# Expert stage of a diffusion step: the finished rows leave inside the next item, a pass opens with a one-column Silu, and GpSimd takes unit 8's low part

**Trace summary.** One profiled execution on the slowest core, in us unless ns is written; L12 is line 12 of the kernel. 1 busy time (PEld: TensorE's weight loads), 2 busy tenths in 40 slices (PEclk: granted clock), 3 DMA queues, 4 the chain that ended last, 5 costly groups with the idle time before them and its releaser, 6 DMA issues.

```text
span 2525.8 us, 45078 instructions
## 1 busy us (share of the span) xinstructions
PE 2202.3 (87%) x17758; PEld 2009.7 (80%) x17758; DVE 1189.6 (47%) x1476; ACT 924.3 (37%) x1179; POOL 888.5 (35%) x389
## 2 busy tenths in 40 slices
PE   5999879888888669999999699596999999999992
PEld 3999867777777669999999699595788778877881
DVE  5000055555554142111121503416888788887886
ACT  3000134444444121100110200003777777777773
POOL 3656122333333526655564266422111121112111
PEclk8999789999999889999999899896999999999996
DMA  6334233333331112222222122215999999999995
GB/s 230 109 126 168 71 118 117 126 123 110 113 124 45 56 33 83 77 65 67 83 79 62 35 83 66 78 47 187 349 353 363 362 348 355 369 363 348 356 364 227
DMA packets 293495, 431.90 MB, mean 171 GB/s; under 512 B 15825, under 2 KB 192074, under 8 KB 293322
## 3 DMA queue, kind: packets, MB, share of 16 engines
q1 hardware_dynamic: 264682, 380.28, 43.4%
q10 hardware_dynamic: 25104, 36.96, 4.3%
q0 software_dynamic: 3600, 13.11, 1.4%
HBM read 406.11 MB, written 27.85 MB: 172 GB/s over the span
## 4 chain that ended last, share of the span: by engine, by line
PE 72%; DVE 9%; issue 8%; ACT 5%; POOL 4%; DMA 1%; DVEq 0%; SPq 0%; POOLq 0%; ACTq 0%
PE psum L695 37%; PE psum L1076 13%; PE psum L1095 7%; PE psum L841 6%; POOL m_lo L459 2%; DVE cy L1733 1%; PE psum L715 1%; ACT m_hi L1534 1%; PE psum L1135 1%; PE psum L816 1%; ACT ojunk L1269 1%; DVE hp L1611 1%; PE psum L1042 1%; DVE qf L1733 1%; DVE a_lo L1618 1%
## 5 line engine op out<-in xcount | busy, mean ns | idle before, releaser
L459 DVE TENSOR_TENSOR m_lo<-m_raw,m_hi 128x2048 fp32r<-128x2048 f32 (+2 forms) x240 | 532.1, 2250 | 114.1 <-ACT m_hi L1534 112.9
L1534 ACT ACTIVATE m_hi<-m_raw 128x2048 fp32r<-128x2048 f32 (+1 forms) x254 | 444.0, 1769 | 63.9 <-PE psum L1076 46.5
L695 PE MATMUL psum<-a_hi,w_hi 128*128 128x320 f32 x1728 | 402.4, 315 | 60.9 <-DVE a_lo L1618 29.1
L517 POOL TENSOR_TENSOR w_hi<-raw,zero 128x2048 fp32r<-128x2048 f32 (+2 forms) x68 | 248.7, 3657 | 509.4 <-PE psum L695 397.7
L695 PE MATMUL psum<-a_lo,w_hi 128*128 128x320 f32 x1728 | 399.0, 313 | 0.0
L695 PE MATMUL psum<-a_hi,w_lo 128*128 128x320 f32 x1728 | 398.5, 312 | 0.0
L695 PEld LDWEIGHTS psum<-a_hi,w_hi 128*128 128x128 f32 x1728 | 292.0, 191 | 69.7 <-issue 38.8
L520 POOL TENSOR_TENSOR w_lo<-raw,w_hi 128x2048 fp32r<-128x2048 f32 (+2 forms) x68 | 329.4, 4844 | 5.3
L695 PEld LDWEIGHTS psum<-a_hi,w_lo 128*128 128x128 f32 x1728 | 293.2, 191 | 0.0
L695 PEld LDWEIGHTS psum<-a_lo,w_hi 128*128 128x128 f32 x1728 | 293.1, 191 | 0.0
L459 POOL TENSOR_TENSOR m_lo<-m_raw,m_hi 128x2048 fp32r<-128x2048 f32 x14 | 63.9, 4567 | 580.3 <-ACT m_hi L1534 580.3
(11 more groups left out here) (330 smaller groups left out, 3319.6 us busy)
## 6 DMA issues: line engine op xcount, KB each, us to landing
m_raw<-in_moe_w_dram SPq DMA_DIRECT2D x376, 512.0 KB, 6.2
m_raw<-in_moe_w_dram SPq DMA_DIRECT2D x112, 384.0 KB, 5.4
raw<-in_mod_w_dram SPq DMA_DIRECT2D x40, 1024.0 KB, 5.6
raw<-in_ffn_w_dram SPq DMA_DIRECT2D x44, 512.0 KB, 4.9
raw<-in_dn_w_in_dram SPq DMA_DIRECT2D x32, 512.0 KB, 4.7
raw<-in_sc_w_in_dram SPq DMA_DIRECT2D x24, 512.0 KB, 4.2
projected<-stage ACTq DMA_DIRECT2D x16, 640.0 KB, 3.1
mod_raw<-in_mod_w_dram SPq DMA_DIRECT2D x8, 1024.0 KB, 13.3
```

The costliest lines, as they stand in the source:

```text
L459: eng.tensor_tensor(m_lo[q][:, 0:n], m_raw[s][:, 0:n], m_hi[q][:, 0:n].bitcast(F32), ALU.subtract)\
L517: pool.tensor_tensor(w_hi[s][:, 0:cols], raw[s][:, 0:cols], zero[:, :].broadcast_to([P, cols]), ALU.add)\
L695: mm = pe.matmul(psum[:, 4 * s + 2 * m + a, 0:HALF], w[:, k, m, :], v[:, k, a * HALF:(a + 1) * HALF], start=(k == 0 and n == 0), stop=(k = ...
L1534: act.activation(m_hi[q][:, 0:n], m_raw[s][:, 0:n], ACT.Copy).then_inc(sem("m_high"), 1)
```

**Starting point.**

- median of three runs: 2528.44 us
- the profiled execution: 2527.64 us
- its span, first to last instruction: 2525.8 us
- TensorE busy: 2202.3 us, 87%
- VectorE, ScalarE, GpSimd busy: 47%, 37%, 35%
- granted TensorE clock, mean: 0.934
- the expert loop, from the first matmul to the last: 1757.72 to 2475.37

**Computes.**

```python
def swiglu(x, w13, w2):
    gate, up = jnp.split(x @ w13, 2, axis=-1)
    return (jax.nn.silu(gate) * up) @ w2

out = jnp.zeros_like(t)
for e in range(N_EXPERTS):
    out = out + gates[:, e:e + 1] * swiglu(t, w13[e], w2[e])
```

**Patch.** The rows of item x - 1 are copied and stored by `rows_out(x)`, which ScalarE runs in step 2 of pass x, ahead of the high part of unit 4, instead of at the end of its own pass; one more call stands behind the loop. So the first pass stores a block of rows that belongs to no item, `routed_rows` grows by one block, and the places in `pos_i` move by 128. A pass of ScalarE begins with a Silu of one column into `m_sg`, from the `spare` tile. GpSimd makes the low part of unit 8 (`BY_POOL`) instead of unit 2, and its gather follows that; VectorE makes unit 2's and leaves out unit 8's; SyncE and TensorE wait on the semaphores accordingly. One of VectorE's two small memsets ahead of the loop goes.

```diff
--- before.py
+++ after.py
@@ -45,6 +45,7 @@
 M_UNITS = N_UP + 6
 M_UNIT = 2048
 M_RAW = 6
+BY_POOL = 8
 MOD_FIRST = 4
 MOD_SLOTS = 6
 MOD_LATE, LATE_PER_HEAD = 40, 5
@@ -68,7 +69,7 @@
     mod_rows_d = nc.dram_tensor("mod_rows", (96, P), F32, kind="Internal").ap()
     alpha_rows_d = nc.dram_tensor("alpha_rows", (32, P), F32, kind="Internal").ap()
     h_d = nc.dram_tensor("h_rows", (T, D), F32, kind="Internal").ap()
-    y_d = nc.dram_tensor("routed_rows", (MAX_ITEMS * P, D), F32, kind="Internal").ap()
+    y_d = nc.dram_tensor("routed_rows", ((MAX_ITEMS + 1) * P, D), F32, kind="Internal").ap()
     ctx = ExitStack()
     with ctx:
         def sb(name, shape, dt=F32, stack=ctx):
@@ -283,13 +284,13 @@
             return M_UNIT if j < M_UNITS - 1 else D
 
         def low_by(j):
-            return "low_pool" if j == 2 else "low_dve"
+            return "low_pool" if j == BY_POOL else "low_dve"
 
         def low_count(x, j):
 
-            if j == 2:
+            if j == BY_POOL:
                 return x + 1
-            return x * (M_UNITS - 1) + (j + 1 if j < 2 else j)
+            return x * (M_UNITS - 1) + (j + 1 if j < BY_POOL else j)
 
 
         block = ctx.enter_context(nc.Block())
@@ -373,8 +374,8 @@
                     sp.wait_ge(sem("split"), i * 2 + (U_DN_IN + s - 1))
                     square_unit(dn_w_in[0], i * 2 + s, s)
 
-            sp.dma_start(y_d[MIN_ITEMS * P:(MIN_ITEMS + 4) * P, :], x_sample[0]).then_inc(sem("y_stored"), 16)
-            sp.dma_start(y_d[(MIN_ITEMS + 4) * P:, :], x_sample[0, 0:(MAX_ITEMS - MIN_ITEMS - 4) * P, :])\
+            sp.dma_start(y_d[(MIN_ITEMS + 1) * P:(MIN_ITEMS + 5) * P, :], x_sample[0]).then_inc(sem("y_stored"), 16)
+            sp.dma_start(y_d[(MIN_ITEMS + 5) * P:, :], x_sample[0, 0:(MAX_ITEMS - MIN_ITEMS - 4) * P, :])\
                 .then_inc(sem("y_stored"), 16)
             sp.wait_ge(sem("split"), U_DN_OUT)
             for q in range(MOD_LATE):
@@ -651,7 +652,7 @@
             n_items = pool.value_load(items[0:1, NI:NI + 1], min_val=1, max_val=MAX_ITEMS)
             with pool.Fori(0, n_items) as x:
                 pool.wait_ge(sem("idx"), x + 2)
-                m_low(pool, x, 2)
+                m_low(pool, x, BY_POOL)
                 gather()
             pool.wait_ge(sem("moe_done"), 2)
             for t in range(TT):
@@ -1538,8 +1539,19 @@
                 act.activation(he_hi[:, 4 * half:4 * half + 4, :].rearrange("p k c -> p (k c)"), psum[:, bank, :], ACT.Copy)\
                     .then_inc(sem("he_hi"), 1)
 
+            def rows_out(x):
+                act.wait_ge(sem("multiplied"), x * M_UNITS + U_MOE)
+                act.wait_ge(sem("y_stored"), x * 16 + 48)
+                act.activation(y_sb[:, :], psum[:, 6:8, :].rearrange("p b c -> p (b c)"), ACT.Copy).then_inc(sem("y_evac"), 1)
+                act.wait_ge(sem("y_evac"), x + 1)
+                act.dma_start(y_d[bass.ds(x * P, P), :], y_sb[:, :]).then_inc(sem("y_stored"), 16)
+
             def routed(x):
+                act.wait_ge(sem("m_prod"), x * 3 + 1)
+                act.activation(m_sg[:, 0:1], spare[:, 0:1], ACT.Silu)
                 for j in range(M_UNITS):
+                    if j == 2:
+                        rows_out(x)
                     if j in (4, 8, 12):
                         c = j // 4 - 1
                         n = M_COLS[c][1]
@@ -1558,11 +1570,6 @@
                         m_high(x, j + 2)
                     else:
                         m_high(x + 1, j + 2 - M_UNITS)
-                act.wait_ge(sem("multiplied"), x * M_UNITS + (U_MOE + M_UNITS))
-                act.wait_ge(sem("y_stored"), x * 16 + 48)
-                act.activation(y_sb[:, :], psum[:, 6:8, :].rearrange("p b c -> p (b c)"), ACT.Copy).then_inc(sem("y_evac"), 1)
-                act.wait_ge(sem("y_evac"), x + 2)
-                act.dma_start(y_d[bass.ds(x * P, P), :], y_sb[:, :]).then_inc(sem("y_stored"), 16)
 
             for t in range(TT):
                 h_out(t)
@@ -1574,7 +1581,8 @@
             turned_in(0, 1, 5)
             with act.Fori(0, n_items) as x:
                 routed(x)
-            act.wait_ge(sem("y_stored"), n_items * 16 + 48)
+            rows_out(n_items)
+            act.wait_ge(sem("y_stored"), n_items * 16 + 64)
             act.activation(ssq[:, 0:1], eps[:, :], ACT.Copy).then_inc(sem("moe_done"), 1)
             for t in range(TT):
                 act.wait_ge(sem(f"y_back{t}"), 32)
@@ -2155,9 +2163,8 @@
             dve.wait_ge(sem("idx_mm"), 1)
             dve.tensor_copy(idx_now[:, :], psum[:, 3, 64:65]).then_inc(sem("idx"), 1)
             step(dve.tensor_copy(idx_all[:, :], psum[:, 3, 64:64 + NI]))
-            step(dve.tensor_copy(pos_i[:, :], pos[:, :]))
-            dve.memset(spare[:, 0:1], 0.0).then_inc(sem("m_prod"), 1)
-            dve.memset(spare[:, 1:2], 0.0).then_inc(sem("y_evac"), 1)
+            step(dve.tensor_scalar(pos_i[:, :], pos[:, :], float(P), None, ALU.add))
+            dve.memset(spare[:, :], 0.0).then_inc(sem("m_prod"), 1)
             n_items = dve.value_load(items[0:1, NI:NI + 1], min_val=1, max_val=MAX_ITEMS)
 
             def turned_low(k, half, bank):
@@ -2188,7 +2195,7 @@
                     if j in (13, 16):
                         turned_low(x + 1, 0 if j == 13 else 1, 5)
                     n_ = (j + 2) % M_UNITS
-                    if n_ != 2:
+                    if n_ != BY_POOL:
                         m_low(dve, x if j + 2 < M_UNITS else x + 1, n_)
 
             m_low(dve, 0, 0)
```

**Outcome.** The edit saved 1.7% of the run time.

The changed kernel takes 2484.4 us, the median of four runs (2484.0 to 2485.98); the kernel before, in runs beside it, 2526.35 (2523.49 to 2529.3). The ratio is 0.9832, with a 95% interval of 0.9819 to 0.9844: 1.7% faster. The profiled execution took 2484.36 us (span 2482.6), against 2527.64 before, a gain of 43.3. By the medians the gain is 2526.35 - 2484.4 = 41.95 us. Lines of the code stand one further down than before up to 1538, the rows' copy and store moved from 1563 and 1565 to 1545 and 1547, and the new Silu is line 1551.

A forecast was written before the change was run, and what follows sets the result against it. TensorE's waits at unit 2 of each expert-stage pass, mostly for GpSimd's low part, were taken to bound the kernel; 38 us from waits plus 6.0 from the clock gave 2528.4 - 44.4 = 2484 us, range 2476 to 2505.

The forecast's parts named there:

- What bounds, and what goes: Expert stage, unit 2: TensorE's late groups lose 3.31 us a pass; without them 50.95 becomes 47.64 us.
- The clock: Four passes at lower granted clock lose 6.0 us; the drops were assumed to go with TensorE's waits.
- ScalarE's boundary: Start of a pass: loop branch 0.42 us, unit 2's high part done at 4.5, due 5.44, so 0.37 goes.
- The table load: ScalarE: of two table loads a pass one goes, off TensorE's path, gaining nothing; a load counts 1.28 us.
- Rival 3: ScalarE: Copy loads a table again behind the one-column Silu; pass 49.1 us, total 2498; chance 5%.
- Rows copied and stored: ScalarE, between high parts of units 3 and 4: costs nothing; held up by over 0.7 us, unit 4 is late.
- Unit 8 on GpSimd: GpSimd's low part takes 3.4 us and costs nothing, margin 0.8; the gather behind it lands by 1947.0, needed at 1949.12.
- The DMA step: Loads in the expert stage: at 377 GB/s a pass is 48.4 us; 48.0 taken, between 47.64 and 48.4.
- Rival 1: The DMA engines bind in the expert stage: pass 49.2 to 49.9 us, total 2500 to 2508; chance 17%.
- The tail: Behind the loop: the last copy of rows stands there as before, costing 0 to 0.4 us.
- The total: Whole kernel: median 2528.4 less a gain of 44.4 gives 2484 us.
- Rival 2: DMA rate fixed and already met: pass stays near 50.95 us, only the clock may gain, 2522 to 2528; chance 2%.

The follow-up runs named there:

- e2: The changed kernel with GpSimd's low part back on unit 2 instead of unit 8; 2506.31 us, ratio 0.9914.
- e5: The changed kernel with GpSimd's low part on unit 10 instead of unit 8, so the gather leaves later; 2549.93 us, ratio 1.0084.
- e3: The changed kernel without the opening one-column Silu; 2478.01 us, ratio 0.9809.
- e4: The changed kernel with rows copied and stored at the end of a pass again, swap and opening Silu kept; 2498.11 us, ratio 0.9868.
- e7: The changed kernel with four more 0.5 MB stores a pass, of rows that nothing reads; profiled execution 2534.45 us.
- e8: The changed kernel without the useless loads of units 2 to 5 behind the last item; 2482.5 us, ratio 0.982.
- e9: The changed kernel run again, unaltered; 2481.45 us, ratio 0.9821 to the kernel before.
- e6: The changed kernel with no low part on GpSimd, VectorE making all 18, and a small new tile; 2477.4 us, ratio 0.9788.
- e11: The changed kernel with one unused tile of 2 columns; 2479.34 us, ratio 0.9816.
- e12: The changed kernel with one unused tile of 16 columns; 2481.87 us, ratio 0.9813.

**Why the prediction was right, and where it was wrong.**

- **What bounds, and what goes.** Right. 0.37 + 2.70 + 0.24 = 3.31 us were to go from a pass; a pass fell from 50.95 to 47.61, by 3.34. Nothing took their place.
- **The clock.** The assumption that the drops go with the waits held: thirteen passes at 1.00. In e2 waits of 1.35 us also leave it at 1.00; in e5, with waits of 3.4, the drops are back. No run changes the clock alone.
- **ScalarE's boundary.** The loop's branch was bounded by 0 and 0.93 and taken at 0.42; it costs nothing that the trace shows. Unit 2's high part ended about 4.1 after the start of unit 0 instead of 4.5, and its low part at 6.3 instead of 6.8. In its new place the rows' copy is followed by ScalarE's next instruction after 0.64 us instead of the 0.93 of the earlier trace rows, so about 0.3 of those stood at the loop's end.
- **The table load.** One of two went, off the path, gaining nothing (e3, e4): right. The 1.38 us drain of the Trainium skill (ScalarE: Activation LUTs, What ACT_TABLE_LOAD costs) isn't in these rows: the load follows the high part after 0.01, and the Silu follows the load after 0.02 (1907.11 + 1.28 = 1908.39, then 1908.41). Rival 3, a reload behind the Silu, didn't happen.
- **Rows copied and stored.** Right: no wait of TensorE at unit 4 or later.
- **Unit 8 on GpSimd.** 3.4 predicted, 3.51 measured; unit 9 on VectorE drawn out, as predicted, to 2.91. But the gather behind it landed 8.8 to 10.0 us after its issue, where 7.0 to 8.9 was taken from the earlier trace rows: beside a fuller DMA queue it takes about 1.4 longer (e2 against before). Issued at 1929.04, it landed by 1939.0 at the latest, with TensorE's turn at 1940.21. The margin was 1.2, not 2.1, and e5 shows what lies behind it.
- **The DMA step failed in size.** 48.0 us was taken for a pass, between TensorE's 47.64 and the 48.4 that 377 GB/s gave. A queue that never runs dry moved 386, and 397 where it binds (e7), so the pass is TensorE's 47.61: 13 x 0.39 = 5.1 us better than the step. Rival 1 falls by a narrow margin, an estimated 1.3 us a pass.
- **The tail.** The last copy was to cost 0 to 0.4; the tail grew by 1.9, for a reason that the prediction didn't have: its store moves beside loads that nothing reads (e8), and it takes longer beside them when GpSimd has unit 8.
- **The total** came within 0.4 us of the median in part by luck. In the profiled executions the loop gave 4.6 us more than the 44.4 predicted: 5.1 from the thirteen passes, less 0.4 in the first, which took 49.51 instead of 49.07. The tail took 1.9 of that back, and an execution whose earlier stages ran 3.9 longer more than the rest. And the forecast started from a median of 2528.44, where the runs beside the changed kernel gave 2526.35. The changed kernel's second set of runs, e9, had a median 3 us lower, 45.8 below the kernel before beside it.
- **Rival 2**, no gain: wrong, the DMA rate rose from 358 to 386 GB/s.

**What to carry to other kernels.**

Price a stall from TensorE's own timeline, as the distance of the late group from where the rhythm of the others puts it: that came out at 3.31 of 3.34 us. A DMA rate read from a queue that runs dry is a floor and not a limit; to know the limit, add transfers until something waits for them. And when two parts of a change relieve the same wait, neither alone shows its share: the swap was worth 2.30 us a pass alone and 1.66 after the rows had moved.

**What was not expected of the hardware.**

- Where tiles lie in on-chip memory changes TensorE's speed: 47.61 against 47.38 us a pass, from one unused tile (e6, e11, e12).
- Every pass loads a table at its start, whether a Copy (e3) or a Silu (the changed kernel) comes first, and a Copy behind the Silu loads none.
- GpSimd's issue of one and the same gather takes 0.96, 2.30 or 2.82 us (e6, changed kernel, before). Where a subtraction of VectorE was running at its start, it ended 0.82 or 0.83 us after that subtraction did; a subtraction that began behind it cost it nothing.
- Loads that nothing reads cost a store issued behind them 2.8 us (e8).
- TensorE's granted clock fell in nine of thirteen passes with waits of 3.4 us (e5), in four with waits of 2.5 (before), and in none with waits of 1.35 (e2).
